# Norm sums of squares: GpSimd adds two chunks before TensorE's ones-matmul

## What was changed

ScalarE's squares go into four buffers in place of three. For each pair of chunks GpSimd waits for both squares and adds them, in bf16, into the first of the two buffers; TensorE runs one ones-matmul on the sum, at the place of the odd chunk, and a pair of buffers is free again after that matmul. GpSimd's program gets the pair sums in the order of the norms: those of tile 0 and 1 behind its first DMA issues, those of a pool window between the gates of one tile and the next, those of an attention window ahead of the masks (P) and behind them (N, F). In the first window one cast of weights is issued behind the first pair of N.

```diff
--- before.py
+++ after.py
@@ -94,7 +94,7 @@
 
         mx = sb("mx", [128, 8, 512], BF16)
         hn = sb("hn", [128, 8, 512], BF16)
-        sqb = [sb(f"sq{i}", [128, 512], BF16) for i in range(3)]
+        sqb = [sb(f"sq{i}", [128, 512], BF16) for i in range(4)]
         actb = sb("actb", [128, FC, 512], BF16)
         qT = sb("qT", [128, 8, 512], BF16)
         kT = sb("kT", [128, 2, 1024], BF16)
@@ -135,7 +135,7 @@
         v_o, v_ho, v_fin = sem("v_o"), sem("v_ho"), sem("v_fin")
 
         g_ini, g_corr, g_fix, g_act, g_pt = sem("g_ini"), sem("g_corr"), sem("g_fix"), sem("g_act"), sem("g_pt")
-        g_add, g_fin = sem("g_add"), sem("g_fin")
+        g_add, g_fin, g_ss = sem("g_add"), sem("g_fin"), sem("g_ss")
 
         def pc(col):
             return par[:, col:col + 1]
@@ -270,15 +270,19 @@
 
         def tensor_program():
             def norm_mm(kind, f, c):
+
+                if c % 2 == 0:
+                    return
                 i = norm_no[kind, f]
-                pe.wait_ge(a_sq, 8 * i + c + 1)
-                if c == 0:
+                p = 4 * i + c // 2
+                pe.wait_ge(g_ss, p + 1)
+                if c == 1:
                     if i > 0:
                         pe.wait_ge(a_ln, i)
                     if kind == "N" and attn_window(f - 1):
 
                         pe.wait_ge(v_y, 8 * (f - 1) + 6)
-                pe.matmul(ps[7][:, :], ones_bf[:, :], sqb[(8 * i + c) % 3][:, :], start=(c == 0), stop=(c == 7)).then_inc(pe_nrm, 1)
+                pe.matmul(ps[7][:, :], ones_bf[:, :], sqb[2 * p % 4][:, :], start=(c == 1), stop=(c == 7)).then_inc(pe_nrm, 1)
 
             def in_projection(l, f):
                 for j in range(11):
@@ -552,14 +556,14 @@
 
             def square(kind, f, c, chunk):
                 k = 8 * norm_no[kind, f] + c
-                if k >= 3:
-                    act.wait_ge(pe_nrm, k - 2)
-                act.activation(out=sqb[k % 3][:, :], in_=hb[f % 3][:, chunk, :], func=AF.Square).then_inc(a_sq, 1)
+                if k >= 4:
+                    act.wait_ge(pe_nrm, k // 2 - 1)
+                act.activation(out=sqb[k % 4][:, :], in_=hb[f % 3][:, chunk, :], func=AF.Square).then_inc(a_sq, 1)
 
             def rstd(kind, f):
                 i = norm_no[kind, f]
                 dst = RS[kind]
-                act.wait_ge(pe_nrm, 8 * i + 8)
+                act.wait_ge(pe_nrm, 4 * i + 4)
 
                 if kind == "P" and f >= 1:
                     if f - 1 < NT:
@@ -1002,6 +1006,17 @@
                 pool.wait_ge(a_rs, norm_no["F", f] + 1)
                 pool.tensor_tensor(out=hb[f % 3][:, c, :], in0=hb[f % 3][:, c, :], in1=rsF[:, :], op=ALU.mult).then_inc(g_fin, 1)
 
+            def pair_sum(kind, f, p):
+
+                n = 4 * norm_no[kind, f] + p
+                pool.wait_ge(a_sq, 2 * n + 2)
+                a, b = sqb[2 * n % 4], sqb[2 * n % 4 + 1]
+                pool.tensor_tensor(out=a[:, :], in0=a[:, :], in1=b[:, :], op=ALU.add).then_inc(g_ss, 1)
+
+            def norm_sums(kind, f):
+                for p in range(4):
+                    pair_sum(kind, f, p)
+
             def cast_piece(i):
 
                 off, ncols = COLS[order[i][0], 0, order[i][2]]
@@ -1078,24 +1093,41 @@
                 cast_piece(i)
             for i in range(EARLY):
                 cast_columns(i)
+            pool.wait_ge(v_ini, 1)
+            norm_sums("P", 0)
             for u in (2, 1):
                 for lv in range(u + 1):
                     for i in range(2):
                         window_sum(0, u, lv, i)
+            norm_sums("N", 0)
+            norm_sums("P", 1)
             for f in range(NF):
                 gates(0 if f < NT else 1, f)
                 if f + 1 < NT:
                     for i in range(2):
                         window_sum(f + 1, 0, 0, i)
+                    norm_sums("P", f + 2)
                     if f == 0:
-                        for i in range(11 + NSLOT, NPIECE0):
+                        for i in range(11 + NSLOT, NPIECE0 - 1):
                             cast_piece(i)
+                    pair_sum("N", f + 1, 0)
+                    if f == 0:
+                        cast_piece(NPIECE0 - 1)
                         pool.dma_start(out=etab[:, :], in_=etab_d[:, :]).then_inc(l_etab, 16)
+                    for p in range(1, 4):
+                        pair_sum("N", f + 1, p)
                 elif f + 1 < NF:
                     if f + 1 == NT:
                         pool.wait_ge(l_etab, 16)
+                    if f + 2 < NF:
+                        norm_sums("P", f + 2)
                     for c in range(8):
                         masks(f + 1 - NT, c)
+                    norm_sums("N", f + 1)
+                    if f >= NT:
+                        norm_sums("F", f)
+                else:
+                    norm_sums("F", f)
 
         sync_program()
         gpsimd_program()
```

## The computation

```python
def rms_norm(x, g):
    xf = x.astype(jnp.float32)
    y = xf * lax.rsqrt(jnp.mean(xf * xf, axis=-1, keepdims=True) + RMS_EPS)
    return (y * g.astype(jnp.float32)).astype(x.dtype)

def reference(x, ...):
    h = x
    for i in range(DEPTH):                      # DEPTH = 2
        hn = rms_norm(h, norm_mix[i])
        if i % 2 == 0:
            mix = pool_mixer(hn, ...)           # causal means over 2/4/8/16 tokens, then a projection
        else:
            mix = swa_sink_attention(hn, ...)   # sliding window of 128 tokens
        h = h + mix
        hn = rms_norm(h, norm_ffn[i])
        h = h + conv_glu_ffn(hn, ...)           # in-projection, conv of width 3, gate, out-projection
    return rms_norm(h, norm_f)
```

## Baseline

| | before |
|---|---|
| time, median of 3 runs | 2650.93 us (2650.65 to 2651.7) |
| the profiled execution's own time | 2654.97 us |
| its span on the slowest core | 2653.9 us |
| TensorE matmul, busy | 2458.6 us (93%) |
| share of the chain that ended last on TensorE | 78% |
| granted clock of TensorE, mean | 0.974 |
| VectorE, busy | 1593.9 us (60%) |
| ScalarE, busy | 1384.3 us (52%) |
| GpSimd, busy | 984.6 us (37%) |
| norm matmuls (L281) | 320, 117.4 us busy |
| squares (L557) | 320, 189.0 us busy |

### Its profile

One profiled execution on the slowest core, in us unless ns is written; L12 is line 12 of the kernel. 1 busy time (PEld: TensorE's weight loads), 2 busy tenths in 40 slices (PEclk: granted clock), 3 DMA queues, 4 the chain that ended last, 5 costly groups with the idle time before them and its releaser, 6 DMA issues.

```text
span 2653.9 us, 44821 instructions; the slowest of 8 cores (2636.4 to 2653.9 us)
## 1 busy us (share of the span) xinstructions
PE 2458.6 (93%) x12944; PEld 1152.9 (43%) x12944; DVE 1593.9 (60%) x2284; ACT 1384.3 (52%) x2706; POOL 984.6 (37%) x1106
## 2 busy tenths in 40 slices
PE   2788999999999999999999999999999999999997
PEld 0333444444444444454454444544544544544543
DVE  6554858575767666547548448347456465465473
ACT  2444545554555454545547537546556466465462
POOL 2442727262636352322215316215324333243151
PEclk7898999999999999999999999999999999999999
DMA  9999958685867766326335335236245245253352
GB/s 225 155 217 241 203 176 206 177 210 169 204 188 197 198 168 217 124 76 240 111 115 178 117 131 205 79 138 213 76 150 193 86 143 187 76 193 117 112 181 97
DMA packets 63019, 430.58 MB, mean 162 GB/s; under 512 B 6976, under 2 KB 6976, under 8 KB 24768
## 3 DMA queue, kind: packets, MB, share of 16 engines
q1 hardware_dynamic: 50544, 325.47, 37.4%
q0 software_dynamic: 6192, 41.42, 11.7%
q10 hardware_dynamic: 6048, 60.82, 6.3%
HBM read 418.25 MB, written 73.40 MB: 185 GB/s over the span
## 4 chain that ended last, share of the span: by engine, by line
PE 78%; DMA 9%; ACT 8%; issue 4%; DVE 2%; ACTq 0%; POOL 0%; SPq 0%; DVEq 0%; POOLq 0%
PE ps L298 39%; PE ps L336 18%; PE ps L419 5%; DMA wslot<-wbf 5%; PE ps L444 4%; PE ps L492 4%; DMA wslot<-wall 3%; PE ps L281 2%; ACT win L648 2%; ACT win L657 1%; PE ps L391 1%; PE ps L460 1%; PE ps L452 1%; ACT sq L557 1%; ACT ta L605 1%
## 5 line engine op out<-in xcount | busy, mean ns | idle before, releaser
L298 PE MATMUL ps<-hn,wslot 128*128 128x512 bf16 x5632 | 1241.3, 382 | 62.0 <-DMA wslot<-wall 23.4
L805 DVE SCALAR_TENSOR_TENSOR ta<-ps,par_s,ta 128x511 f32<-128x511 f32 (+1 forms) x1408 | 961.8, 742 | 292.1 <-ACT ulast L610 251.9
L298 PEld LDWEIGHTS ps<-hn,wslot 128*128 128x128 bf16 x5632 | 553.1, 98 | 744.0 <-issue 95.3
L605 ACT ACTIVATE ta<-ps,par_s 128x512 f32<-128x512 f32 x704 | 543.3, 777 | 498.1 <-PE ps L298 497.4
L336 PE MATMUL ps<-actb,wslot 128*128 128x512 bf16 x2816 | 674.8, 387 | 3.2 <-DMA wslot<-wall 2.7
L980 POOL TENSOR_TENSOR actb<-ta 128x512 bf16<-128x512 f32 x352 | 452.2, 1285 | 423.1 <-ACT ta L589 417.9
L336 PEld LDWEIGHTS ps<-actb,wslot 128*128 128x128 bf16 x2816 | 269.5, 99 | 339.5 <-issue 54.7
L970 POOL TENSOR_TENSOR ta<-ta,corr 128x4 f32<-128x4 f32 x308 | 101.4, 329 | 743.5 <-DVE ta L805 742.6
L557 ACT ACTIVATE sq<-h 128x512 bf16<-128x512 f32 x320 | 189.0, 623 | 258.9 <-PE ps L281 118.4
L1066 POOL TENSOR_TENSOR win<-win,etab_s 128x512 bf16<-128x512 f32 x120 | 139.0, 1158 | 338.9 <-ACT win L648 338.9
L589 ACT ACTIVATE ta<-ta 128x512 f32<-128x512 f32 x352 | 223.7, 635 | 56.4 <-POOL ta L970 49.3
(11 more groups left out here) (77 smaller groups left out, 1393.1 us busy)
## 6 DMA issues: line engine op xcount, KB each, us to landing
wslot<-wbf SPq DMA_DIRECT2D x205, 1024.0 KB, 6.0
wslot<-wbf SPq DMA_DIRECT2D x120, 704.0 KB, 4.3
wbf<-wall POOLq DMA_DIRECT2D x21, 1024.0 KB, 17.9
hmid<-h ACTq DMA_DIRECT2D x8, 2048.0 KB, 9.5
h<-hmid ACTq DMA_DIRECT2D x16, 1024.0 KB, 8.7
out<-h ACTq DMA_DIRECT2D x8, 2048.0 KB, 9.5
wslot<-wall POOLq DMA_DIRECT2D x11, 1024.0 KB, 29.0
wbf<-wslot SPq DMA_DIRECT2D x11, 1024.0 KB, 16.6
```

The source lines that it names most:

```text
L298: mm = pe.matmul(ps[ch % 6][:, :], wslot[s][:, kc * 512 + sub * 128: kc * 512 + sub * 128 + 128], hn[:, kc, :], start=(kc == 0), stop=(kc ...
L605: act.activation(out=TA[k % 4][:, ag, :], in_=ps[ch % 6][:, :], func=AF.Identity, bias=pc(cb_col(l, jj, ag)), scale=pc(cw_col(l, 2, jj, ag ...
L805: dve.scalar_tensor_tensor(out=TA[k % 4][:, ag, sh:512], in0=ps[ch % 6][:, 0:512 - sh], scalar=pc(cw_col(l, tap, jj, ag)), in1=TA[k % 4][: ...
```

## Timing with the edit

Change in run time: +0.49%.

The changed kernel is slower: a median of 2662.86 us against 2650.65 us, of 11 runs each. The ratio is 1.0049, with a 95% interval from 1.0034 to 1.0063; 0.0049 x 2650.65 us is 13 us. The ratios leave out the slow executions, in which one die or both ran at a lower granted clock and the time was over 1.5% longer; the medians include them. In the profiled executions the mean granted clock of the cores' TensorE is 0.974 to 0.983 before and 0.976 to 0.979 after, so the mean hardly differs.

The account below looks back on a forecast made before the run. The prediction took TensorE to bound the kernel and summed -10.5 us (pool windows), +15 us (attention windows with the last tile's tail) and +6 us (start) to +10 us: 2661 us, range 2645 to 2676.

Parts of the forecast that it names:

- P: Attention window: after the value matmuls only four squares fit ahead; other two pairs end about 1.0 us later than 1680.6 us.
- N: Attention window: last square depends on the last output projection; add costs 1.3 us against 0.9 us saved, +0.5 us.
- F: Attention window: matmuls already wait for squares; a third pair, squared late, delays the next in-projection about 0.8 us more.
- TensorE bounds the kernel: Whole kernel: TensorE busy 93% of the span, 78% of the chain; dropping 160 ones-matmuls saves 35 us at most.
- seven windows: Pool windows: squares and adds keep up; nearly all of 8 x 0.22 us kept, about 1.5 us each, -10.5 us.
- three places of an attention window: TensorE already waits for squares there, so the add lands on the path: 2 us or more a window, about +15 us.
- The price of the add: GpSimd, every pair: estimated 1.1 us for the add and about 0.2 us for the extra hop.
- the way to the other side: If the add takes 0.7 us and weight transfers hide start delays, attention windows come out even: 2641 us; faster 0.20.
- the start: Start of the kernel: GpSimd issues its casts before adding, and one later cast waits behind sums: about +6 us.
- late cast: At the start: one later cast waits behind the sums while DMA is full; part of the about +6 us.

## Review

### Why the prediction was right, point by point

The kernel became slower by 0.49%, 13 us, to 2662.9 us; 2661 us had been forecast. The main cause is that TensorE waits for GpSimd's adds in the attention windows of the second layer: in tiles 8 to 14, on the slowest core, its idle time that ends with a square or an add went from 6.0 us to 46.1 us, and the dropped matmuls gave back only about 17 us of it. With pairs in those windows alone the kernel was 0.72% slower than before, and with pairs everywhere else but not there it was 0.38% faster.

That TensorE bounds the kernel, so that a dropped matmul is worth 0.22 us where nothing else is waited for, is borne out. In the six pool windows of tiles 1 to 6, where groups of output matmuls stand between the ones-matmuls, the time fell by 10.7 us (10.2 us between two runs on one chip, with and without pairs there), 1.8 us a window, and 8 x 0.22 us is 1.76 us. The prediction counted 1.5 us for each of seven windows, -10.5 us.

That the add lands on the path in three places of an attention window is borne out: P, the norm before a later tile's mixer; N, the norm before the feed-forward; and F, the final norm. That TensorE already waited for squares there holds for P and F; at N it hardly did, the last square came just in time, and the wait of 1.50 us in front of the last matmul is new. P was said to end about 1.0 us later and measured 0.89 us; N was said to lose 0.5 us and lost 0.65 us; F was said to lose 0.8 us and lost 0.95 us. The whole window lost 2.6 us where "2 us or more" stood, and tiles 7 to 15 lost 18.6 us where +15 us stood.

The reason given for P and F, that only four squares fit ahead of the matmuls, is shown by a run: with eight buffers for the squares of the attention windows, and the pairs kept everywhere, the kernel took 0.9984 of the time before, 17 us less than with four by the ratios (1.0049 with four) and 11.8 us less in the stretch of tiles 8 to 14, where 16.8 us had been lost. P's and F's delays were then gone, while N kept its 0.65 us. So most of the loss is not the add's latency as such. It is a set of four buffers used in turn, which only a matmul at the far end of a longer chain frees: matmul, two squares of 0.62 us, an add of 1.15 us, and the matmul again.

The price of the add, 1.1 us, was an estimate from the f32 operations of GpSimd at 1.1 to 1.3 us. The bf16 adds took 1.15 us in the median and 1.23 us in the mean, so the way to the other side, an add of 0.7 us, fell with that. The Trainium skill, page "GPSIMD Engine Reference", section "3.1 Elementwise — side-by-side cycle accounting", gives about 2.6 cycles per element for an elementwise operation with two inputs; at that page's 1.2 GHz, 512 elements are about 1.1 us, an estimate with which the median agrees.

One term of the sum was mis-sized: the start. The prediction counted about +6 us for GpSimd's late adds and a late cast. The delay is there: GpSimd's first add began at 18.21 us, behind its casts, the reciprocal root of the first P at 24.59 us in place of 18.10 us, and the first in-projection at 69.4 us in place of 60.3 us. But tile 1 began only 0.8 us later, or about 2.6 us without the 1.8 us that tile 0's pool window gained. The start hides in the wait for weights. The in-projection group in the first 1000 us, on the slowest core before and then after (busy us, mean ns, idle before and what ended it):

```profile
L298 PE MATMUL ps<-hn,wslot 128*128 128x512 bf16 x2464 | 549.3, 385 | 46.1 <-DMA wslot<-wall 23.4 <-DMA wslot<-wbf 11.6 <-DVE ta L805 8.0
```

```profile
L302 PE MATMUL ps<-hn,wslot 128*128 128x512 bf16 x2464 | 546.4, 384 | 37.8 <-DMA wslot<-wall 13.9 <-DMA wslot<-wbf 11.3 <-DVE ta L809 7.8
```

The idle time of the group fell from 46.1 us to 37.8 us, and the part that ends with a weight piece from memory (wslot<-wall) from 23.4 us to 13.9 us. These are two different cores; on the later one, core 1, that part was 21.3 us before. It all lies in tile 0, which became 8.3 us shorter, 1.8 us by its pool window and the rest by less waiting. No cost of the late cast shows. So the part of the forecast in which "the start hides its delays behind the weight transfers" came true, though it stood on the other side's account. The errors of the terms, about +4 us in the attention windows (18.6 against 15), -2 us in the seven pool windows (7 x 1.8 against 10.5) and -3 us at the start (2.6 against 6), nearly cancelled; that the total is closer than its parts is luck.

The strongest rival for the cause, that GpSimd's adds slow the other engines, fell: with as many adds at the same places on unused tiles, and eight matmuls per norm, the time was 1.0006 of the time before (0.9996 to 1.0016). The granted clock of TensorE is no rival of size either: after the new wait in P it dropped to the lower of its levels for some 3 us, but TensorE had waited for attention scores just there, and over tiles 8 to 14 the output matmuls took 5.7 us more and that wait 6.8 us less.

It stays open in part why the ratio of the runs gives 13 us (9 to 17 us) and the stretches of one execution of each kernel 8.7 us. The two profiled executions differ by only 4.2 us: 2654.97 us before, 4.3 us above the median, and 2659.13 us after, 3.7 us below it; the stretches are means over cores, and the time is that of the slowest. The two halves measured apart, -0.38% and +0.72%, add up to 0.34%, 9 us, the lower end of the interval. So about 9 us fits all that was measured, and nothing shows where more would come from.

### What to carry to other kernels

Here, moving work off the busiest engine paid where that engine had other work in its queue between the pieces, and cost where it waited for their producer or got it just in time. Read that from the chain of waits and the timeline stage by stage, since one and the same edit was worth -10 us in the first layer, with the start, and +19 us in the second. When a stage is put between a producer and a consumer, count the buffers again: with two pairs in flight P and F paid the added latency at each refill, and with four pairs they did not; N, whose last square has nothing behind it to hide the add, paid in both.

### What the hardware showed that was not expected

VectorE's scaling for the in-projection (it reads the tile h and the reciprocal root, both in SBUF) is slowed while GpSimd adds beside it. Its eight operations in one attention window, before and after (shortest, median and longest in ns, first and last start in us):

```profile
L719 DVE SCALAR_TENSOR_TENSOR hn<-h,par_s,rsN x8: 743/743/750, 1949.5 to 1954.2; 128x512 bf16<-128x512 f32 x8
```

```profile
L723 DVE SCALAR_TENSOR_TENSOR hn<-h,par_s,rsN x8: 737/749/1646, 1944.7 to 1952.1; 128x512 bf16<-128x512 f32 x8
```

The eight take 8.1 us instead of 5.4 us; the median stays and single operations double, and the two adds beside them took 2.91 us, where two adds in P with eight buffers took 2.27 us. With pairs only at the start and in the pool windows, so with no adds here, the eight stay at 5.4 us; beside adds on unused tiles they took 6.96 us, with single operations of up to 1530 ns. The Trainium skill, page "SBUF — State Buffer", section "Who interferes with whom", says that a VectorE instruction with two SBUF inputs contends with a GpSimd instruction that reads SBUF; the trace agrees, with 1646 ns against 743 ns. In the changed kernel no idle time of the in-projection in tiles 8 to 14 ends with this scaling, since TensorE waited for F before it. With eight buffers for the squares, where F came sooner, the chain of waits ran through it (the window of tile 11):

```profile
1932.87 3.32 DVE hn L743 x3
...
1936.64 3.63 DVE hn L743 x4
...
1940.41 1.67 PE ps L322 x7
```

TensorE waits there for the scaled tiles, 2.9 us in tiles 8 to 14 together, so with more buffers the slower VectorE is one of the next limits.

The granted clock of TensorE fell after its new wait in P, here in the window of tile 11. In the changed kernel it was busy for 1.93 us of the 5 us from 1860 us on; from 1866 to 1869 us the granted clock was 0.50, the lower of its two levels (1.2 GHz), where it was 1.00 (2.4 GHz) in the same place before (1871 to 1875 us). The output matmuls behind P and the scores behind them, before and then after:

```profile
1871.20 2.10 PE L336 MATMUL ps<-actb,wslot 128*128 128x512 bf16 x9
1874.72 0.40 PE L391 MATMUL ps<-qT,kT 64*128 64x256 bf16 x4 [1.42 <-ACT win L648]
```

```profile
1865.02 3.42 PE L340 MATMUL ps<-actb,wslot 128*128 128x512 bf16 x9
1868.56 0.61 PE L395 MATMUL ps<-qT,kT 64*128 64x256 bf16 x4
```

The nine took 3.42 us instead of 2.10 us. It cost next to nothing, since before TensorE waited 1.42 us right behind them and now it does not. In tiles 8 to 14 each core had 6 to 9 such drops after the change and at most 3 before.
